# A linear-attention stage on one core: which projection fills the gaps, when the next head's coefficients are made, and how sampled rows are multiplied

**Profile.** One profiled execution on the slowest core, in us unless ns is written; L12 is line 12 of the kernel. 1 busy time (PEld: TensorE's weight loads), 2 busy tenths in 40 slices (PEclk: granted clock), 3 DMA queues, 4 the chain that ended last, 5 costly groups with the idle time before them and its releaser, 6 DMA issues. The chain is left out here.

```text
span 2267.4 us, 37830 instructions
## 1 busy us (share of the span) xinstructions
PE 2070.7 (91%) x16137; PEld 1393.5 (61%) x16137; DVE 868.8 (38%) x2212; ACT 581.1 (26%) x1481; POOL 132.4 (6%) x144
## 2 busy tenths in 40 slices
PE   8898989898989898599999999589878999999998
PEld 5565657575756565456777777455666666666543
DVE  3545364545454545301666666434321000010112
ACT  2323232323232223000445444233351000000000
POOL 1001010101000000000000000022120000000000
PEclk9999999999999999799999999799997999999999
DMA  4101010101020100402000000398695111110011
GB/s 134 38 11 49 11 49 12 48 11 48 14 54 19 41 21 2 148 19 68 20 10 11 11 10 1 92 321 298 246 348 173 42 33 32 32 48 17 0 65 60
DMA packets 121585, 151.22 MB, mean 67 GB/s; under 512 B 27866, under 2 KB 105090, under 8 KB 112866
## 3 DMA queue, kind: packets, MB, share of 16 engines
q1 hardware_dynamic: 110724, 76.78, 12.1%
q0 software_dynamic: 10704, 72.16, 8.9%
HBM read 136.83 MB, written 16.26 MB: 68 GB/s over the span
## 5 line engine op out<-in xcount | busy, mean ns | idle before, releaser
L824 PE MATMUL g_ps<-hT,W 128*128 128x352 f32 x1440 | 497.7, 474 | 0.2 <-issue 0.2
L824 PEld LDWEIGHTS g_ps<-hT,W 128*128 128x128 f32 x1440 | 253.4, 192 | 100.3 <-issue 7.5
L2550 DVE SCALAR_TENSOR_TENSOR m_sg<-m_sg,m_ps 128x352 f32<-128x352 f32 x48 | 25.0, 521 | 361.2 <-PE m_ps L2490 361.2
L1563 PE MATMUL p_ps<-hT,Wpair 128*128 128x352 f32 x384 | 129.4, 466 | 1.5 <-DMA Wpair<-in_w_in_dram 0.9
L2502 PE MATMUL m_ps<-m_Wo,m_mixed 128*128 128x512 f32 (+1 forms) x288 | 124.0, 592 | 1.4 <-DVE m_mixed L2553 1.4
L2516 ACT ACTIVATE m_sg<-m_ps 128x352 f32<-128x352 f32 x48 | 22.2, 463 | 387.6 <-PE m_ps L2483 387.6
L2483 PE MATMUL m_ps<-hT,Wgates 128*128 128x352 f32 x384 | 118.0, 466 | 1.5 <-DVEq L2539 1.5
L2483 PE MATMUL m_ps<-hT,m_Wgates 128*128 128x352 f32 x384 | 115.6, 459 | 0.0
L2483 PEld LDWEIGHTS m_ps<-hT,Wgates 128*128 128x128 f32 x384 | 74.1, 193 | 43.2 <-issue 1.9
L1979 PE MATMUL s_ps<-identity,s_G 128*128 128x128 f32 x512 | 75.6, 291 | 27.3 <-ACT s_XT L2194 19.3
L2483 PEld LDWEIGHTS m_ps<-hT,m_Wgates 128*128 128x128 f32 x384 | 73.0, 190 | 40.6
(11 more groups left out here) (416 smaller groups left out, 3366.9 us busy)
## 6 DMA issues: line engine op xcount, KB each, us to landing
W<-in_w_in_dram SPq DMA_DIRECT2D x32, 512.0 KB, 5.6
n_x<-in_x_prompt_dram SPq DMA_DIRECT2D x8, 512.0 KB, 7.8
g_S<-in_state_gdn_dram SPq DMA_DIRECT2D x8, 512.0 KB, 4.2
out_dram<-g_S POOLq DMA_DIRECT2D x8, 512.0 KB, 3.9
Wpair<-in_w_in_dram SPq DMA_DIRECT2D x16, 256.0 KB, 3.9
Wgates<-in_w_in_dram SPq DMA_DIRECT2D x8, 512.0 KB, 5.3
m_Wgates<-in_w_in_dram SPq DMA_DIRECT2D x8, 512.0 KB, 4.6
m_Wo<-in_w_out_dram SPq DMA_DIRECT2D x1, 4096.0 KB, 14.7
```

The lines of the kernel that those rows point to most:

```text
L824: ins = pe.matmul(ps[:, k.bank, 0:w], W[:, c_, kt, :], hT[:, kt, t0:t0 + w], start=kt == 0, stop=kt == KT - 1)
L1563: ins = pe.matmul(ps[:, fill_bank(n), 0:w], W[:, "qz".index(x), kt, :], hT[:, kt, t0:t0 + w], start=kt == 0, stop=kt == KT - 1)
```

**Starting point.**

| | us |
|---|---|
| median of 3 runs | 2275.66 (2271.69 to 2277.02) |
| profiled execution | 2269.16 |
| its span, first to last instruction | 2267.4 |
| TensorE busy in it | 2070.7 (91%) |
| VectorE, ScalarE, GpSimd busy | 868.8, 581.1, 132.4 |

**Computes.**

```python
qkv = silu(conv4(h @ w_qkv))          # causal convolution of four taps, then SiLU
q, k = l2norm(q) * 128**-0.5, l2norm(k)
# chunks (128 tokens here): T = inverse of the unit lower triangle I + A
A = strict_lower(beta * (k @ k.T) * decay)
u, w = T @ (v * beta), T @ (k * beta * exp(gc))
for chunk in chunks:                  # state S is 128 x 128
    v_new = u - w @ S
    o = (q * exp(gc)) @ S + lower(q @ k.T * decay) @ v_new
    S = S * last + (k * exp(gc_last - gc)).T @ v_new
o = rmsnorm(o) * gain * silu(z)       # z: a fourth projection of the head
```

**Patch.**

- TensorE: a head's gap list is now k, q, v of the next head and then its own z (the last head has z alone). So k fills the levels, q and v the chunk loop, z the head's end. v's first transposes move to levels 0 and 1. The sums of squares move to after the chunk loop of the head before; the decay transposes are split.
- VectorE: the body of the head's start is split into three functions of the same instructions: `roots(i)` (sums to squared norms), `coefficients(i)` and `lower(i)` (the triangle product); all three are called one head ahead, at the head's end, with two buffers for the coefficients. k's and q's taps stand in the chunk loop, v's at the head's end; none in the levels. z's gate stands after v's SiLU, ahead of the output products.
- Sampled rows: `WTm` and `qdm` become one operand `QWm` of 64 columns, one matmul for each sequence in place of two; both results lie in one VectorE bank, and VectorE in place of ScalarE scales the sampled output.
- Rings: `gdn_lines` lists all heads in one order, with the class `Line` in place of `Ring`. The tile of z's tanh is its own. GpSimd's power of the next head comes before this head's stores.

The diff, cut to its core:

```diff
-        WTm = sb("WTm", [P, NB, SAMPLE])
-        qdm = sb("qdm", [P, NB, SAMPLE])
+        QWm = sb("QWm", [P, NB, 2 * SAMPLE])
...
+            load_weights("k", 1)
+            load_weights("q", 1)
+            for i in range(HEADS):
+                if i:
+                    if i + 1 < HEADS:
+                        for x in "kq":
+                            sp.wait_ge(proj_filled, RP.at(f"{x}2", i).full)
+                            load_weights(x, i + 1)
+                if i + 1 < HEADS:
+                    sp.wait_ge(proj_filled, RP.at("v2", i).full)
+                    load_weights("v", i + 1)
+                if i:
+                    sp.wait_ge(proj_filled, RP.at("z2", i - 1).full)
+                    load_weights("z", i)
+                    sp.wait_ge(S0_stored, 16 * i)
+                    load_states(i)
...
+                early = [(i + 1, "k", s) for s in range(3)] if more else [(i, "z", s) for s in range(3)]
...
-                evac(i, "z", 0)
-                tanh(i, "v")
                 turned(i, "v", 0)
                 turned(i, "v", 1)
+                evac(*early[0])
+                turned(i, "v", 2)
...
-                evac(i, "z", 2)
-                act.wait_ge(proj_emptied, RP.at("z2", i).done)
-                act.activation(zt, zh[:], ACT.Tanh).then_inc(z_tanh, 1)
+                evac(*early[2])
...
-                act.wait_ge(z_ready, i + 1)
+                if not more:
+                    z_gate(i)
                 for t in range(PT):
-                    if more and t in (1, 2, 5, 6):
-                        evac(i + 1, *{1: ("k", 0), 2: ("k", 1), 5: ("q", 0), 6: ("q", 1)}[t])
+                    if more and t in (1, 2, 5, 6, 7):
+                        evac(i + 1, *{1: ("q", 0), 2: ("q", 1), 5: ("v", 0), 6: ("v", 1), 7: ("v", 2)}[t])
...
+                    if more and t == 2:
+                        tanh(i + 1, "k")
                     if more and t == 3:
-                        evac(i + 1, "k", 2)
+                        evac(i + 1, "q", 2)
+                        square(i + 1, "k")
+                    if more and t == 5:
+                        tanh(i + 1, "q")
                     if more and t == 6:
-                        tanh(i + 1, "k")
+                        square(i + 1, "q")
                     if not more and t < 6:
                         tails(t)
-                if more:
-                    evac(i + 1, "q", 2)
-                    square(i + 1, "k")
-                output(i, PT)
-                act.wait_ge(act_emptied, RA.at(f"O{PT}", i).done)
+                act.wait_ge(act_emptied, RA.at(f"O{PT - 1}", i).done)
+                act.wait_ge(dve_emptied, RD.at("V8", i).done)
                 act.activation(Dm[:], Ot[:], ACT.Square).then_inc(squared, 1)
                 if more:
-                    evac(i + 1, "v", 0)
                     decays(i + 1)
-                    tanh(i + 1, "q")
-                    evac(i + 1, "v", 1)
-                    square(i + 1, "q")
-                    evac(i + 1, "v", 2)
+                    evac(i, "z", 0)
+                    tanh(i + 1, "v")
+                    evac(i, "z", 1)
+                    evac(i, "z", 2)
+                    z_gate(i)
 
...
-            evac(0, "v", 0)
+            for s in range(3):
+                evac(0, "v", s)
             tanh(0, "q")
             square(0, "q")
-            for s in (1, 2):
-                evac(0, "v", s)
+            tanh(0, "v")
...
+                z_parts = [(i, "z", s, kt) for s in range(3) for kt in range(KT)]
+                next_parts = [(i + 1, x, s, kt) for x in "kqv" for s in range(3) for kt in range(KT)]
+                parts = iter(next_parts + z_parts if more else z_parts)
...
-                sums(i)
+                turn(i, "k", 0)
                 products(i, 4)
                 products(i, 0)
-                turn(i, "k", 0)
                 turn(i, "k", 1)
                 products(i, 1)
-                fill(z_parts, 3)
+                products(i, 2)
                 turn(i, "k", 2)
-                products(i, 2)
-                fill(z_parts, 2)
                 products(i, 3)
-                level_y(i, 0)
-                fill(z_parts, 2)
-                for m in range(1, len(LEVELS)):
-                    level_y(i, m)
-                    fill(z_parts, 1)
-                    level_u(i, m)
-                    fill(z_parts, 1)
-                    if m == 3:
+                fill(3)
+                for m in range(len(LEVELS)):
+                    for n in range(2):
+                        level_y(i, m, n)
+                    if m == 0:
                         pe.wait_ge(y_ready, 3 * i + 4)
                         turn(i, "v", 0)
+                    if m == 1:
                         turn(i, "v", 1)
+                    fill(1 if m else 2)
+                    if m:
+                        for n in range(2):
+                            level_u(i, m, n)
+                        fill(1)
...
+                if more:
+                    sums(i + 1)
...
-                pe.matmul(bank[0:SAMPLE, 0:P], TTp[0:SAMPLE, PT, :], vs[0:SAMPLE, PT, :], start=True, stop=False)
                 for b in range(NB):
-                    ins = pe.matmul(bank[0:SAMPLE, 0:P], WTm[:, b, :], S0[:, b, :], start=False, stop=b == NB - 1)
...
-                k, obank = act_bank("O8", i)
-                pe.wait_ge(act_emptied, k.free)
-                for b in range(NB):
-                    pe.matmul(obank[0:SAMPLE, 0:P], qdm[:, b, :], S0[:, b, :], start=b == 0, stop=False)
-                fill(next_parts, 3)
-                pe.wait_ge(dve_emptied, RD.at("V8", i).done)
-                pe.matmul(obank[0:SAMPLE, 0:P], Eup[0:SAMPLE, SEQ:T], vn[0:SAMPLE, :],
-                          start=False, stop=True).then_inc(act_filled, 1)
+                    pe.matmul(bank[0:2 * SAMPLE, 0:P], QWm[:, b, :], S0[:, b, :], start=b == 0, stop=False)
+                pe.matmul(bank[SAMPLE:2 * SAMPLE, 0:P], TTp[0:SAMPLE, PT, :], vs[0:SAMPLE, PT, :], start=False, stop=True
+                          ).then_inc(dve_filled, 1)
+                fill(2)
+                pe.wait_ge(vn8_ready, i + 1)
+                pe.matmul(bank[0:SAMPLE, 0:P], Eup[0:SAMPLE, SEQ:T], vn[0:SAMPLE, :],
+                          start=False, stop=True).then_inc(o8_filled, 1)
...
+                fill(4)
                 if more:
-                    decays(i + 1)
-                fill(next_parts, 16)
+                    decays(i + 1, 0)
+                    decays(i + 1, 1)
+                    fill(3)
+                    decays(i + 1, 2)
+                fill(16)
...
+            sums(0)
...
-                v.wait_ge(z_tanh, i + 1)
-                step(v.scalar_tensor_tensor(zh[:], zt, 1.0, zh[:], ALU.add, ALU.mult))
-                v.memset(Ot[:, PT, :], 0.0).then_inc(z_ready, 1)
...
+                if more:
+                    raw_rows(i + 1, "k")
+                    tap(i + 1, "k", 0)
                 for t in range(PT):
                     k, bank = dve_bank(f"V{t}", i)
                     v.wait_ge(dve_filled, k.full)
                     v.tensor_copy(vn[:], bank[:, 0:P]).then_inc(dve_emptied, 1)
+                    if more and t == 1:
+                        tap(i + 1, "k", 2)
+                    if more and t == 2:
+                        tap(i + 1, "k", 3)
                     if more and t == 4:
-                        raw_rows(i + 1, "k")
-                        tap(i + 1, "k", 0)
+                        raw_rows(i + 1, "q")
+                        tap(i + 1, "q", 0)
                     if more and t == 5:
-                        tap(i + 1, "k", 2)
+                        tap(i + 1, "q", 2)
...
+                        step(v.tensor_tensor(QWm[:, :, SAMPLE:2 * SAMPLE], rep(WT[:, SEQ:T], 1, NB), c["seqcol"], ALU.mult))
+                        step(v.tensor_tensor(QWm[:, :, 0:SAMPLE], rep(qdT[:, SEQ:T], 1, NB), c["seqcol"], ALU.mult))
...
+                    if more and t == 0:
+                        tap(i + 1, "k", 1)
+                    if more and t == 3:
+                        silu(i + 1, "k")
                     if more and t == 4:
-                        tap(i + 1, "k", 1)
+                        tap(i + 1, "q", 1)
                     if more and t == 5:
-                        tap(i + 1, "k", 3)
+                        tap(i + 1, "q", 3)
+                    if more and t == 6:
+                        silu(i + 1, "q")
                 if more:
-                    silu(i + 1, "k")
-                    raw_rows(i + 1, "q")
-                    tap(i + 1, "q", 0)
-                    tap(i + 1, "q", 1)
-                k, bank = dve_bank("V8", i)
-                v.wait_ge(dve_filled, k.full)
-                v.tensor_copy(vn[0:SAMPLE, :], bank[0:SAMPLE, 0:P]).then_inc(dve_emptied, 1)
+                    roots(i + 1)
+                else:
+                    z_gated()
+                v8, bank = dve_bank("V8", i)
```

(109 more changed lines are left out.)

125 lines of the change are left out of this document (63 added, 62 removed).

**Outcome.** Change in run time: -2.6%.

| us | before | after |
|---|---|---|
| median of 4 runs each | 2273.68 (2270.68 to 2277.02) | 2214.04 (2212.57 to 2221.69) |
| ratio | | 0.9741, 95% interval 0.9721 to 0.9761 |
| profiled execution | 2269.16 | 2221.69 |
| its span | 2267.4 | 2219.9 |
| interval from head to head, mean of six | 108.39 | 102.18 |

The forecast was 2220 us, with 2205 to 2244 as the range. Between the medians lie 59.6 us, between the profiled executions 47.5: that of after is the slowest of its four runs, and that of before is faster than its four. The granted clock of a whole execution goes with it: 0.971 in the profile of before, 0.967 in that of after, 0.970 to 0.972 in after's other three.

The account below looks back on a forecast made before the run. TensorE was taken as the bound, busy 2070.7 of 2267.4 us. Heads 1 to 6 (-45.6), head 7 (-7.0) and head 0 (0) gave -53, so 2216 to 2222.7, forecast 2220 us; range 2205 to 2244 (8 in 10).

Parts of the forecast that it names:

- C: Rival: the same latencies reappear at other waits (power, coefficients, output), leaving the products' gain: 2258 to 2275 us; chance 0.06.
- The wait of 2.0 us: Head's start: TensorE's second product matmul waits 2.0 us for z's chain and the first output product.
- Sampled rows, 1.87: Head's end: merging two 32-column groups into one of 64 columns saves 1.87 us of TensorE per head.
- Taps in the chunk loop, 0.1: VectorE's taps among the chunk loop's copies cost TensorE 0 to 0.2 us per head, taken as 0.1.
- B: Rival: taps in the chunk loop delay VectorE's copies, +7.4 us per head, 2325 us in all; chance 0.07.
- The levels' 1.24 + 0.36 + 0.79: Levels: waits for masked products, first T matrices and v's SiLU go entirely, these us per head.
- Head 0, "0": Head 0: a front 4.7 us later is balanced by vanished waits and saved products; net 0, within -3 to +6.
- Head 7, -7.0: Last head to the end: start, levels, W, sampled products and sums together save 7.0 us.
- The interval, -7.6: Heads 1 to 6, each: waits -7.84, new wait +2.0, taps +0.1, sampled products -1.87, so -7.6 us.
- up to 3.5 us were to come back: Intervals: the mean is 0.6 us above full clock; shorter waits return some of it, up to 3.5 us.
- Rival A: Head's end loses 4.5 us per head to a later z chain, clock and issue waits: about 2252 us; chance 0.17.
- The sum, -53: Linear-attention stage: heads 1 to 6 save 45.6 us, the last head 7.0, head 0 nothing; together 53.

Follow-up runs that it names:

- The short taps: Kernel before with v's second to fourth convolution taps done on 4 of 1024 prompt columns only: 2271.17 us, 0.9985 of the kernel before.
- the eight moved projections: Changed kernel with eight projections per head moved from the chunk loop into the levels: 2205.38 us, 0.9684 of the kernel before.
- the control: The changed kernel itself, unaltered, run again beside the experiments: 2215.25 us, 0.9738 of the kernel before.
- head 0's experiment: Changed kernel with head 0's tanh and square of q ahead of ScalarE's second and third v evacuations: 2210.45 us, 0.9713 of the kernel before.
- the short power: Kernel before with GpSimd's power done for k's 9 of 18 columns only: 2248.97 us, 0.9898 of the kernel before.
- the combined kernels: Changed kernel plus projections before the second product, head 0's reordering and eight projections into levels: 2197.16 us, again 2197.00; with ScalarE's second evacuation earlier too, 2189.94.

**Why the prediction was right, step by step.**

- **Bound and mechanism: right.** TensorE bounds the stage, the waits of the earlier trace rows were latency of the order, and moving the chains beside projections took them away. C is refuted: the normalised output is ready at 195.47, 17.0 us behind the loop's end (the sums start at 178.44; said L+17), and TensorE comes at L+21.4 (said L+21).
- **The wait of 2.0 us: right.** 1.89, at the second product matmul, released by the output product, in seven heads. The chain's parts lie within some 0.3 us of those worked out from the earlier trace rows.
- **Sampled rows, 1.87: right** in this kernel: 1.84, and the wider weight load cost nothing. As an edit by itself, beside its twin, the second group is worth 1.19.
- **Taps in the chunk loop, 0.1: nothing.** No wait for a copy stands there in heads 0 to 6. TensorE's rows where q's taps stand keep a pitch of 4.67 us, so B is refuted:

```profile
269.68 0.38 PE L1018 MATMUL g_ps<-g_vn,g_Eup 128*128 128x128 f32 x2
...
274.35 0.38 PE L1018 MATMUL g_ps<-g_vn,g_Eup 128*128 128x128 f32 x2
```

- **The levels' 1.24 + 0.36 + 0.79: mis-sized.** The prediction took them off in full, held that the issue row "waits for nothing that the order of work decides", and set "+3 or so" for it beside the sum. The rows did go, but the issue rows rose from 11.0 to 17.7, 0.84 us per head. The short taps show this exchange for the 1.24, and the eight moved projections show that order does decide it.
- **Head 0, "0": right by its sum** (199.81 for 199.78; the control has 197.78), the wait before Y longer as said.
- **Head 7, -7.0:** -8.5, and -7.4 in the control's profile. The difference wasn't taken apart.
- **The interval, -7.6: met at full clock, in part by luck.** The three intervals of before at a granted 1.00 last 107.80, 106.70 and 108.03, after's one 99.89; head 0's experiment, the same kernel from there on, has two, 99.92 and 99.07. So 107.5 less 99.9 is 7.6. But idle time fell by 5.1 where 5.7 was forecast (the issue rows), and busy time by 2.5 (98.1 to 95.6) where 1.87 was. The sampled group is 1.84 of that; where the other 0.7 lies wasn't taken apart. The two misses cancel.
- **The clock: up to 3.5 us were to come back.** In the profiled pair the sign is wrong. Intervals of after are granted 0.94 to 1.00, mean 0.975, those of before 0.99, and the mean interval fell by 6.2, not 7.6. TensorE's busy time above that at 1.00 is 13.9 us over after's six intervals and 6.3 over before's, so the clock explains 7.6 of the 8.4 that the six are short. The 1.89 us wait takes part in it: behind it the next 4 us were granted 0.57 to 0.67 in five of seven heads, in after and in the control, and when projections fill it, none of the six intervals shows a drop there. But the pair was not typical. By whole executions the kernel before was granted 0.963 to 0.972 in its runs beside the experiments, 0.9687 on average, and the changed kernel 0.966 to 0.972 in eight runs, 0.969 on average. As an estimate, (1 - clock) times the time is 71 us before and 68 after: over all runs some 3 came back, about as said.
- **Rival A** is there in kind: the new wait costs clock behind it, and the issue rows grew. It was priced at 4.5 us per head; in the profiled pair it came in at about 1.4, in the medians at nothing that can be seen. The argument against it, "the one interval shown ran at 1.00 with a 2.8 us wait in it", was weak: three intervals of that same profile were granted 0.97 or 0.98, and head 1 has 0.60 around the end of the same wait.

The sum, -53, lies between the profiles' -47.5 and the medians' -59.6. The interval of the ratio stands for some 54 to 63 us, so the medians are nearer to the edit and the sum is a little small.

**What to carry to other kernels.**

Price a wait of the bounding engine twice: by its length, and by what it does behind it (the granted clock falls, or instructions catch up under it). So one that goes may give more than its length, as the k transpose's did (25 for 11), or nearly nothing, as the taps' did (3 for 10). Compare clocks over many executions and not by one pair of profiles: here the pair had the sign wrong. Where rows say "issue" in a run of very short matmuls, put longer matmuls between them, and count the matmuls from restart to restart: a constant count names the supply of instructions.

**What the runs showed of the hardware that was not expected.**

- **Supply of instructions.** Restarts after issue waits lie 126 matmuls with their loads apart (252 instructions), 3.6 to 4.2 us in heads 0 and 4 of after and in the short-tap run. The instruction queue's packets are 1.97 MB / 120 = 16.4 kB each, one per 4 us there. The Trainium skill ("Runtime: NRT & Kernel Launch", Instruction fetch mechanics) says that instructions come in 16 KiB blocks of 256 and that crossing one is mostly hidden: the block agrees, the hiding doesn't hold in these levels (17.7 us in after). Why a packet takes 4 us is not settled.
- **The clock.** With a wait of 1.9 us at each head's start, or issue waits of 1.0 and 1.9 us close together, stretches were granted 0.53 to 0.67, near the lower level of 1.2 GHz. Not every such wait did it: two of after's seven, in the third interval and in the last head, kept 1.00. Nor does every wait near it count: with waits of 1.4 and 1.3 us in each of its six intervals the short power had 1.00 in all of them, as the combined kernels had with 1.05 and with 0.70 at most.
- **Overlap.** Two groups of matmuls with 32 columns, written into different partitions of one bank, took 3.18 us together, not 3.8.
